# Reordering the weight sums on GpSimd and one PSUM copy on ScalarE in a fast-product FFN

## The chip, the cores and the metric

The kernel runs on one core of one Trainium2 chip. The metric is device time in microseconds of one launch, the median of several executions. The engines are named as in the profile: PE is TensorE (matmul), PEld its weight load, DVE VectorE, ACT ScalarE, POOL GpSimd, SP SyncE, which here only issues DMAs.

## The reference

One inference step of a two-layer encoder for 640 tokens (512 of a prompt, 8 times 16 of running streams), all in float32. Each layer is a half-weighted SwiGLU FFN, a mixer, and a second half-weighted FFN; a final norm ends it.

```python
def swiglu(h, w_gate, w_up, w_down):
    return (jax.nn.silu(h @ w_gate) * (h @ w_up)) @ w_down

for layer in range(DEPTH):                                # DEPTH = 2
    x = x + 0.5 * swiglu(rms_norm(x, norm_g[layer, 0]), ...)   # d_model 1024, d_ff 2816
    x = x + mixer(rms_norm(x, norm_g[layer, 1]))
    x = x + 0.5 * swiglu(rms_norm(x, norm_g[layer, 2]), ...)
```

The four FFNs are most of the work. The mixers (attention and a short convolution in layer 0, a pooling in layer 1) are not touched by the change.

## The kernel before

Activations are held transposed, features on partitions and tokens in two halves of 320 columns. Each float32 operand is split into a high part (rounded, written by ACT as `hi`) and a low part (the rest, written by DVE as `lo` = raw - hi), and every product is three matmuls: hi by hi, hi by lo, lo by hi (lines 882 to 884 in the fast part).

**Groups.** The 22 hidden tiles of an FFN go in four groups of 4, 6, 6 and 6. Group 0 uses plain products. The others compute gate and up projection with a seven-product scheme (Winograd's form of Strassen's): a 2x2 block product with 7 instead of 8 block products. For groups 1 and 2 the down projection is done in the same way, in four "fold" steps q = 0 to 3; group 3's is plain. So each FFN has 26 fast steps: six in-steps (i = 0 to 5) and four folds for group 1, the same for group 2, six in-steps for group 3. "Pass" means the ten steps of group 1 or group 2.

**One step n** loads one pair of weight tiles, four quarters: raw[0] = A11, raw[1] = A12 (first tile), raw[2] = A21, raw[3] = A22 (second tile), 512 columns each, 384 in a fold. Its seven products have slots 0 to 6. They need A11 and A12 (slots 0, 1), S1 = A21 + A22 and A22 (slots 4, 5), S2 = S1 - A11 and S3 = A11 - A21 (slots 2, 3), and S4 = A12 - S2 (slot 6).

**POOL** makes the sums (`block_and_weight_sums`, line 2390 on; `weight_sum`, line 2376, gives each in two halves of 256 or 192 columns, all recorded as line 2379, and counts `sum_done` up by one for each). S1 overwrites raw[2] in place; S2, S3, S4 go to the tile `sums`, which has one copy, so POOL waits (`fast_split`) until DVE has split the sums of the step before. The release is DVE's low split of part 3.

**Splits.** The weights of a step are split in four parts, on ACT by `fast_high(s, part)` (line 1284, recorded as line 1295) and then on DVE by `fast_low` (line 1736, recorded as line 1739), in the order 1, 2, 3, 4: part 1 is A11 and A12; part 2 is S1 and A22; part 3 is S2 and S3; part 4 is S4. Part 1 and 2 of step n+1 are split while step n is multiplied; parts 3 and 4 in step n+1 itself. TensorE waits for them with `fast_split` (line 875).

**TensorE's order** in an in-step that is not the last of its group: (n,0), (n-1,3), (n,4), (n,1), (n-1,5), (n,2), (n,6), where (n,3) means step n, slot 3. Slots 2, 3 and 5 follow slot 0 in one PSUM chain and add into what stands in its bank; so what stands there after slot 2 has to be copied away before slot 3 adds more. `in_product` (line 903) waits for `copy_done` there: line 912 for slot 3.

**Copies and gates.** ACT copies the bank after slots 0, 4 and 2 (`copy`, line 1355, recorded as line 1364). DVE adds slot 1, 6 or 3 to the copy (gate low, line 1853; gate high, line 1859; up high, line 1865), ACT applies SiLU (lines 1349, 1353), DVE multiplies gate and up (lines 1874, 1882). In groups 1 and 2 the hidden values are then the moving operand of a seven-product fold, so their differences are made too: for even i - 1 a hidden difference (DVE line 1888) that ACT then splits with `upper_split` (line 1368), for odd i - 1 three hidden sums 0, 1, 2 (DVE line 1898), split on ACT by `hidden_sum` (line 1373) and on DVE by line 1903. In a fold, DVE adds each product to x (line 1925), and slot 3 waits until slot 2 has been added (line 926).

In the code of ACT's `in_step` the flag `even` holds at i = 1, 3, 5 and `odd` at i = 2, 4 (groups 1 and 2 only), since both speak of i - 1. I call i = 1 and 3 even steps, i = 2 and 4 odd ones.

All engines' orders are written out by hand; semaphores alone tie them. SP issues loads in one queue; a weight load into a slot waits for the last sum that reads the slot (`in_free`, line 501).

Of the kernel before, what the change touches and what calls it, by code (L numbers as in the profile page):

```python
# [9 lines left out]
ALU = mybir.AluOpType  # L10
# [109 lines left out]
def step_of(index, g, i):  # L120

    return N_STEPS * index + STEPS.index(("in", g, sum(GROUPS[:g]) + i) if i < GROUPS[g] else ("out", g, i - GROUPS[g]))


def product_at(s, slot):

    return len(PRODUCT_AT) * (s // N_STEPS) + PRODUCT_AT[s % N_STEPS, slot]
# [12 lines left out]
def read_at(fast, which):  # L140


    order = ("low gate", "high up", "high gate") if fast % 6 == 5 else ("low gate", "high gate", "high up")
    return 3 * fast + order.index(which) + 1
# [20 lines left out]
def sums_at(index, g, pair, t):  # L165

    return 3 * (len(SEVEN) * 3 * index + 3 * SEVEN.index(g) + pair) + t + 1
# [12 lines left out]
def landed(n):  # L180

    return 32 * (n // 2 + 1) + (32 if n >= IN_CHUNK["mix"] + 1 else 0)
# [53 lines left out]
def build(nc, ins, outs):  # L236
# [7 lines left out]
    with ExitStack() as stack:  # L244
# [5 lines left out]
        def over(name, shape, at, dt=F32):  # L250

            return nc.alloc_sbuf_tensor_at(name, shape, dt, offset=at)
# [41 lines left out]
        sums = over("sums", [P, 3, 4 * P], arena + 30720)  # L294
# [81 lines left out]
        def sem(name):  # L376
            return keep(nc.semaphore(name))
# [46 lines left out]
        sum_done, fast_hi, fast_split = sem("sum_done"), sem("fast_hi"), sem("fast_split")  # L424
# [72 lines left out]
        def chunk_of(index, f):  # L497

            return FAST * index + f - PLAIN
# [17 lines left out]
        def split_source(s, part):  # L517

            if part in (3, 4):
                return sums[:, 0:2, 0:width_of(s)] if part == 3 else sums[:, 2:3, 0:width_of(s)]  # L520
            return step_raw(s, load_number(s))[part - 1]

        def split_target(tensor, s, part):

            slots = tensor[:].rearrange("p j t (h k) c -> p (j t h) (k c)", h=2)
            chosen = {1: slice(0, 2), 2: slice(4, 8, 3) if s % N_STEPS % 2 else slice(4, 6), 3: slice(2, 4), 4: slice(6, 7)}[part]
            return slots[:, chosen, 0:width_of(s)]
# [10 lines left out]
        def load_number(s):  # L538

            return IN_CHUNK[FFN_PHASE[s // N_STEPS]] + PLAIN + s % N_STEPS  # L540
# [21 lines left out]
        def hidden_sum_source(t):  # L562

            return psum[:, (2, 3, 1)[t], 0:HALF]
# [4 lines left out]
        def chain_bank(s, slot):  # L569

            return CHAIN_BANK[slot][s % N_STEPS % 2]
# [648 lines left out]
        def _(act):  # L1220
# [63 lines left out]
            def fast_high(s, part):  # L1284


                n = load_number(s)
                act.wait_ge(in_landed[n % 2], landed(n))
                if s % N_STEPS:
                    act.wait_ge(prod_mm, max(product_at(s - 1, slot) for slot in {1: (0, 1), 2: (4,), 3: (2, 3), 4: (6,)}[part]))  # L1290
                if part == 2 and s % N_STEPS > 1:
                    act.wait_ge(prod_mm, product_at(s - 2, 5))
                if part > 1:
                    act.wait_ge(sum_done, 4 * s + {2: 1, 3: 3, 4: 4}[part])
                act.activation(split_target(in_hi, s, part), split_source(s, part), ACT.Copy).then_inc(fast_hi, 1)  # L1295

            def block_split(name):
# [49 lines left out]
            def gate_high(fast):  # L1347
                act.wait_ge(evac_done, read_at(fast, "high gate"))
                act.activation(high_gate, high_gate, ACT.Silu).then_inc(gate_done, 1)
# [5 lines left out]
            def copy(s, fast, slot):  # L1355

                act.wait_ge(prod_mm, product_at(s, slot))
                if slot == 2:  # L1360
                    act.wait_ge(evac_done, read_at(fast, "low gate"))
                elif fast:
                    act.wait_ge(evac_done, read_at(fast - 1, {0: "high gate", 4: "high up"}[slot]))
                act.activation(second_copy if slot == 4 else first_copy, psum[:, chain_bank(s, slot), 0:HALF], ACT.Copy).then_inc(copy_done, 1)
# [5 lines left out]
            def hidden_sum(index, g, pair, t):  # L1370

                act.wait_ge(tsum_done, sums_at(index, g, pair, t))
                act.activation(ht_hi[:, t, pair], hidden_sum_source(t), ACT.Copy).then_inc(tsum_hi, 1)

            def lower_split(index, g, i):

                hidden_split(i, 0, hidden_at(index, g, i, 0), lower_of(g, i))

            def upper_split(index, g, i):

                hidden_split(i, 1, hidden_at(index, g, i, 1), hidden_high_source(g, i))

            def in_step(index, g, i):


                s, fast = step_of(index, g, i), chunk_of(index, sum(GROUPS[:g]) + i)
                last = i == GROUPS[g] - 1
                more = not last or g in SEVEN
                behind, pair = i > 0, (i - 1) // 2
                odd = g in SEVEN and behind and (i - 1) % 2  # L1390
                even = g in SEVEN and behind and (i - 1) % 2 == 0
                if behind:
                    gate_high(fast - 1)
                copy(s, fast, 0)
                if s % N_STEPS:
                    fast_high(s, 3)
                    fast_high(s, 4)
                if behind and not even:
                    upper_split(index, g, i - 1)
                if not last:  # L1400
                    copy(s, fast, 4)
                if odd:
                    hidden_sum(index, g, pair, 0)
                    hidden_sum(index, g, pair, 1)
                if more:
                    fast_high(s + 1, 1)
                gate_low(fast)
                if more and not last:
                    fast_high(s + 1, 2)
                if behind:  # L1410
                    lower_split(index, g, i - 1)
                if last:
                    copy(s, fast, 2)
                    copy(s, fast, 4)
                    if more:
                        fast_high(s + 1, 2)
                if not last:
                    copy(s, fast, 2)
                if even:
                    upper_split(index, g, i - 1)  # L1420
                if odd:
                    hidden_sum(index, g, pair, 2)

            def fold_splits(index, g):

# [204 lines left out]
            for step, (c, half) in enumerate(MIX_UNITS):  # L1630
# [7 lines left out]
                if kind == "conv":  # L1638

                    act.wait_ge(u_done, conv + 1)  # L1640
                    for dst, src in conv_views(j, half, 0):
                        last = act.activation(dst, src, ACT.Copy, scale=vec[:, V_CONV + j:V_CONV + j + 1])
# [725 lines left out]
        def _(pool):  # L2368
# [7 lines left out]
            def weight_sum(to, a, b, op, width):  # L2376

                for part in (slice(0, width // 2), slice(width // 2, width)):
                    last = pool.tensor_tensor(to[:, part], a[:, part], b[:, part], op)  # L2379
                last.then_inc(sum_done, 1)  # L2380

            def block_and_weight_sums(phase, index):

                if index == 3:
                    pool.wait_ge(rows_stored, 16 * 9)
                less(index, mix_f[1], b22_f, b12_f, "B22")
                less(index, b12_f, b12_f, b11_f, "T3")
                less(index, mix_f[0], b22_f, b12_f, "T1")
                less(index, mix_f[2], b21_f, mix_f[0], "T2")
                for i in range(N_STEPS):  # L2390
                    s = N_STEPS * index + i
                    n, width = load_number(s), width_of(s)
                    own = step_raw(s, n)
                    raw = [own[t][:, h] for t in range(2) for h in range(2)]
                    pool.wait_ge(in_landed[n % 2], landed(n))
                    weight_sum(raw[2], raw[2], raw[3], ALU.add, width)
                    if i == 0:
                        pool.wait_ge(block_lo, 7 * index + BLOCKS.index("B21") + 1)
                    if s:
                        pool.wait_ge(fast_split, 4 * (s - 1) + 3)  # L2400
                    pool.wait_ge(sum_done, 4 * s + 1)
                    weight_sum(sums[:, 0], raw[2], raw[0], ALU.subtract, width)
                    pool.wait_ge(sum_done, 4 * s + 2)
                    weight_sum(sums[:, 1], raw[3], sums[:, 0], ALU.subtract, width)
                    if s:
                        pool.wait_ge(fast_split, 4 * (s - 1) + 4)
                    weight_sum(sums[:, 2], raw[1], sums[:, 0], ALU.subtract, width)
# [88 lines left out]
```

## Time and profile before

| what | value |
|---|---|
| median of 3 executions | 1995.59 us (1994.91 to 1997.72) |
| profiled execution | 1997.72 us, one of these three |
| its span, first to last instruction | 1995.9 us |
| PE busy | 1985.7 us (99%) |
| DVE busy | 1427.7 us (72%) |
| ACT busy | 930.6 us (47%) |
| POOL busy | 897.1 us (45%) |
| mean granted TensorE clock | 0.999 |

A matmul of 320 columns is shown with 0.31 us, but the next begins 0.15 us after it: matmuls are pipelined and their ends are modelled. So "busy" hides short pauses of TensorE; they show as larger distances between the starts of matmuls in the timeline. Idle time of the other engines costs nothing by itself.

### The profile page before, as it was taken

To read this page: it belongs to the slowest core of one execution; us is meant where nothing else is said; L and a number is where in the kernel's file an instruction comes from. 1 tells how busy PE (TensorE), PEld (TensorE's weight loads), DVE (VectorE), ACT (ScalarE), POOL (GpSimd) and SP (SyncE) were. 2 spreads that over 40 slices of the span, in tenths; PEclk is the share of its full clock that TensorE was granted. 3 is DMA by queue.
4 is the path that set the end of the run, shared out by engine and by line. 5 is a ranking of instruction groups with operands and counts; after the bars stand their busy time and mean duration, and the time that the engine had idled before them with its cause. 6 is when DMAs were issued, how large, how long until landed. Compare 5 with 4: busy or idle time off the path is not lost.

```text
span 1995.9 us, 35101 instructions
## 1 busy us (share of the span) xinstructions
PE 1985.7 (99%) x13462; PEld 1959.7 (98%) x13462; DVE 1427.7 (72%) x2327; ACT 930.6 (47%) x1642; POOL 897.1 (45%) x979
## 2 busy tenths in 40 slices
PE   9999999999999999999999999999999999999998
PEld 8999999999999999999999999999999999999998
DVE  5778687764766667868767668778767866878665
ACT  6345454543444435445455345354545535455443
POOL 2556666602000055666660336666721355666640
PEclk9999999999999999999999999999999999999999
DMA  6232324323222223232432222322432223232412
GB/s 160 75 85 64 106 70 116 96 59 89 71 68 65 54 74 85 65 106 69 117 101 75 64 64 75 96 80 83 109 108 69 67 59 84 70 106 64 120 39 85
DMA packets 312853, 165.28 MB, mean 83 GB/s; under 512 B 15539, under 2 KB 310271, under 8 KB 312688
## 3 DMA queue, kind: packets, MB, share of 16 engines
q1 hardware_dynamic: 307840, 157.31, 28.6%
q0 software_dynamic: 2672, 4.65, 1.0%
q8 instruction: 109, 1.79, 0.4%
q10 hardware_dynamic: 2176, 1.07, 0.2%
q14 instruction: 56, 0.46, 0.1%
HBM read 159.01 MB, written 4.00 MB: 82 GB/s over the span
## 4 chain that ended last, share of the span: by engine, by line
PE 85%; DVE 8%; issue 3%; ACT 2%; POOL 1%; DMA 0%; SPq 0%; ACTq 0%; DVEq 0%
PE psum L882 16%; PE psum L883 16%; PE psum L884 15%; PE psum L733 12%; PE psum L735 11%; PE psum L734 11%; DVE in_lo L1739 3%; DVE f_lo L1907 1%; POOL sums L2379 1%; DVE psum L1898 1%; ACT in_hi L1295 1%; PE psum L1182 1%; DVE ht_lo L1903 1%; DVE psum L1859 1%; PE psum L795 0%
## 5 line engine op out<-in xcount | busy, mean ns | idle before, releaser
L2379 POOL TENSOR_TENSOR sums<-in_raw,sums 128x256 f32<-128x256 f32 (+1 forms) x416 | 434.6, 1074 | 12.1 <-DVE in_lo L1739 4.0
L2379 POOL TENSOR_TENSOR sums<-in_raw 128x256 f32<-128x256 f32 (+1 forms) x208 | 184.4, 906 | 437.8 <-DVE in_lo L1739 385.4
L882 PE MATMUL psum<-xg_hi,in_hi 128*128 128x320 f32 x1152 | 356.8, 310 | 1.8 <-DVE psum L1859 1.8
L884 PE MATMUL psum<-xg_hi,in_lo 128*128 128x320 f32 x1152 | 356.0, 309 | 0.0
L883 PE MATMUL psum<-xg_lo,in_hi 128*128 128x320 f32 x1152 | 355.9, 309 | 0.0
L1739 DVE TENSOR_TENSOR in_lo<-in_raw,in_hi 128x1024 fp32r<-128x1024 f32 (+1 forms) x208 | 275.1, 1324 | 47.3 <-ACT in_hi L1295 47.0
L882 PE MATMUL psum<-mix_hi,in_hi 128*128 128x320 f32 x864 | 267.8, 310 | 0.0
L883 PE MATMUL psum<-mix_lo,in_hi 128*128 128x320 f32 x864 | 267.0, 309 | 0.0
L884 PE MATMUL psum<-mix_hi,in_lo 128*128 128x320 f32 x864 | 267.0, 309 | 0.0
L1295 ACT ACTIVATE in_hi<-in_raw 128x1024 fp32r<-128x1024 f32 (+1 forms) x208 | 205.1, 992 | 116.4 <-PE psum L884 116.3
L733 PE MATMUL psum<-xg_hi,in_hi 128*128 128x320 f32 x800 | 252.9, 316 | 0.2
L734 PE MATMUL psum<-xg_lo,in_hi 128*128 128x320 f32 x800 | 247.6, 309 | 0.0
L735 PE MATMUL psum<-xg_hi,in_lo 128*128 128x320 f32 x800 | 247.5, 309 | 0.0
L1295 ACT ACTIVATE in_hi<-sums 128x1024 fp32r<-128x1024 f32 (+1 forms) x208 | 154.9, 790 | 151.3 <-PE psum L884 127.0
L882 PEld LDWEIGHTS psum<-xg_hi,in_hi 128*128 128x128 f32 x1152 | 216.2, 188 | 3.9 <-DVE psum L1859 3.9
L883 PEld LDWEIGHTS psum<-xg_lo,in_hi 128*128 128x128 f32 x1152 | 216.3, 188 | 0.0
L884 PEld LDWEIGHTS psum<-xg_hi,in_lo 128*128 128x128 f32 x1152 | 216.3, 188 | 0.0
L1739 DVE TENSOR_TENSOR in_lo<-sums,in_hi 128x1024 fp32r<-128x1024 f32 (+1 forms) x208 | 190.1, 944 | 30.0 <-ACT in_hi L1295 27.5
L733 PE MATMUL psum<-f_hi,f_out_hi 128*128 128x320 f32 x640 | 198.7, 310 | 0.3
L735 PE MATMUL psum<-f_hi,f_out_lo 128*128 128x320 f32 x640 | 197.8, 309 | 0.0
L734 PE MATMUL psum<-f_lo,f_out_hi 128*128 128x320 f32 x640 | 197.8, 309 | 0.0
L2379 POOL TENSOR_TENSOR in_raw<-in_raw 128x256 f32<-128x256 f32 (+1 forms) x208 | 168.7, 830 | 20.8 <-DMA in_raw<-in_ffn_w_up 20.8
(267 smaller groups left out, 4509.6 us busy)
## 6 DMA issues: line engine op xcount, KB each, us to landing
in_raw<-in_ffn_w_gate SPq DMA_DIRECT2D x87, 512.0 KB, 4.0
in_raw<-in_ffn_w_up SPq DMA_DIRECT2D x86, 512.0 KB, 5.3
in_raw<-in_ffn_w_down SPq DMA_DIRECT2D x64, 384.0 KB, 4.2
out_raw<-in_ffn_w_down SPq DMA_DIRECT2D x32, 384.0 KB, 3.6
out_raw<-in_ffn_w_down SPq DMA_DIRECT2D x32, 256.0 KB, 2.9
in_raw<-in_mix_w_in SPq DMA_DIRECT2D x14, 512.0 KB, 4.7
out<-y_nat SPq DMA_DIRECT2D x5, 512.0 KB, 3.4
in_raw<-in_mix_w_in SPq DMA_DIRECT2D x8, 256.0 KB, 4.5
```

The lines of the kernel that those rows point to most:

```text
L733: pe.matmul(dst, w_hi, v_hi, start=first, stop=False)
L734: pe.matmul(dst, w_hi, v_lo, start=False, stop=False)
L735: return pe.matmul(dst, w_lo, v_hi, start=False, stop=last)
L882: pe.matmul(dst, w_hi[:, k], v_hi, start=k == 0 and slot in (0, 1, 4), stop=False, skip_group_check=True)
L883: pe.matmul(dst, w_hi[:, k], v_lo, start=False, stop=False, skip_group_check=True)
L884: end = pe.matmul(dst, w_lo[:, k], v_hi, start=False, stop=k == wide - 1, skip_group_check=True)
L1182: last = pe.matmul(dst[:, at:at + matrix.shape[1]], rows, matrix, start=(q == 0), stop=(q == len(parts) - 1), skip_group_check=True)
L1295: act.activation(split_target(in_hi, s, part), split_source(s, part), ACT.Copy).then_inc(fast_hi, 1)
L1739: dve.tensor_tensor(split_target(in_lo, s, part), split_source(s, part), split_target(in_hi, s, part).bitcast(F32), ALU.subtract).then_inc ...
L1859: dve.tensor_tensor(high_gate, psum[:, chain_bank(s, 6), 0:HALF], first_copy, ALU.add).then_inc(evac_done, 1)
L1898: dve.tensor_tensor(hidden_sum_source(t), a, b, ALU.subtract).then_inc(tsum_done, 1)
L2379: last = pool.tensor_tensor(to[:, part], a[:, part], b[:, part], op)
```

## The change

Two edits, with a third line that follows from them.

On POOL, the sum S3 is made directly as A11 - A21 instead of A22 - S2, which has the same value. It has to read raw[2] before S1 overwrites it, so it now comes first, and it writes to `sums`, so it comes behind the release by DVE. S1, S2 and S4 follow. S1 stood ahead of the release before. S3 is now the first of a step's four counts of `sum_done`, S1 the second, S2 the third, S4 the fourth, and ACT's split of part p waits for count 4s + p: part 2 now for two sums instead of one.

On ACT, in in-steps other than a group's last, the copy of slot 2 moves behind `upper_split` (even steps) or behind the split of hidden sum 2 (odd steps).

```diff
@@ ACT, fast_high
                 if part > 1:
-                    act.wait_ge(sum_done, 4 * s + {2: 1, 3: 3, 4: 4}[part])
+                    act.wait_ge(sum_done, 4 * s + part)
@@ ACT, in_step
-                if not last:
-                    copy(s, fast, 2)
                 if even:
                     upper_split(index, g, i - 1)
                 if odd:
                     hidden_sum(index, g, pair, 2)
+                if not last:
+                    copy(s, fast, 2)
@@ POOL, block_and_weight_sums
                     pool.wait_ge(in_landed[n % 2], landed(n))
-                    weight_sum(raw[2], raw[2], raw[3], ALU.add, width)
                     if i == 0:
                         pool.wait_ge(block_lo, 7 * index + BLOCKS.index("B21") + 1)
                     if s:
                         pool.wait_ge(fast_split, 4 * (s - 1) + 3)
+                    weight_sum(sums[:, 1], raw[0], raw[2], ALU.subtract, width)
                     pool.wait_ge(sum_done, 4 * s + 1)
+                    weight_sum(raw[2], raw[2], raw[3], ALU.add, width)
+                    pool.wait_ge(sum_done, 4 * s + 2)
                     weight_sum(sums[:, 0], raw[2], raw[0], ALU.subtract, width)
-                    pool.wait_ge(sum_done, 4 * s + 2)
-                    weight_sum(sums[:, 1], raw[3], sums[:, 0], ALU.subtract, width)
+                    pool.wait_ge(sum_done, 4 * s + 3)
                     if s:
                         pool.wait_ge(fast_split, 4 * (s - 1) + 4)
                     weight_sum(sums[:, 2], raw[1], sums[:, 0], ALU.subtract, width)
```

POOL's instructions of the second fast step of the first FFN, before. `in_raw<-in_raw` is S1, `sums<-in_raw` S2, then S3 and S4; each in two halves; in brackets the semaphores waited for.

```order
L2379 TENSOR_TENSOR in_raw<-in_raw 128x256 [waits in_landed1]
L2379 TENSOR_TENSOR in_raw<-in_raw 128x256
L2379 TENSOR_TENSOR sums<-in_raw 128x256 [waits sum_done,fast_split]
L2379 TENSOR_TENSOR sums<-in_raw 128x256
L2379 TENSOR_TENSOR sums<-in_raw,sums 128x256 [waits sum_done]
L2379 TENSOR_TENSOR sums<-in_raw,sums 128x256
L2379 TENSOR_TENSOR sums<-in_raw,sums 128x256 [waits fast_split]
L2379 TENSOR_TENSOR sums<-in_raw,sums 128x256
```

The same step now; the first `sums<-in_raw` is S3, the second S2.

```order
L2379 TENSOR_TENSOR sums<-in_raw 128x256 [waits fast_split,in_landed1]
L2379 TENSOR_TENSOR sums<-in_raw 128x256
L2379 TENSOR_TENSOR in_raw<-in_raw 128x256 [waits sum_done]
L2379 TENSOR_TENSOR in_raw<-in_raw 128x256
L2379 TENSOR_TENSOR sums<-in_raw 128x256 [waits sum_done]
L2379 TENSOR_TENSOR sums<-in_raw 128x256
L2379 TENSOR_TENSOR sums<-in_raw,sums 128x256 [waits fast_split,sum_done]
L2379 TENSOR_TENSOR sums<-in_raw,sums 128x256
```

S1 has moved behind the wait for `fast_split` and behind one other sum.

ACT in even step i = 1 of group 1 (first FFN), the difference: `t<-psum` by line 1364 is copy 2, the first `f_hi<-psum` by line 1368 the lower split, the second the upper split; line 1349 is the SiLU of the high gate in the step after.

```order
 L1295 ACTIVATE in_hi<-in_raw 128x1024 [waits prod_mm,sum_done,in_landed0]
-L1368 ACTIVATE f_hi<-psum 128x320 [waits hidden_done]
-L1364 ACTIVATE t_51<-psum 128x320 [waits evac_done,prod_mm]
-L1368 ACTIVATE f_hi<-psum 128x320 [waits hidden_done]
+L1368 ACTIVATE f_hi<-psum 128x320 [waits hidden_done] x2
+L1364 ACTIVATE t_51<-psum 128x320 [waits evac_done,prod_mm]
 L1349 ACTIVATE psum<-psum 128x320 [waits evac_done]
```

Copy 2 now waits, in ACT's queue, for the upper split.

ACT in odd step i = 2: `ht_hi<-psum` by line 1373 is the split of hidden sum 2.

```order
 L1368 ACTIVATE f_hi<-pair_low 128x320 [waits hidden_done]
-L1364 ACTIVATE t_51<-psum 128x320 [waits evac_done,prod_mm]
-L1373 ACTIVATE ht_hi<-psum 128x320 [waits tsum_done]
+L1373 ACTIVATE ht_hi<-psum 128x320 [waits tsum_done]
+L1364 ACTIVATE t_51<-psum 128x320 [waits evac_done,prod_mm]
 L1349 ACTIVATE psum<-psum 128x320 [waits evac_done]
```

Copy 2 now waits for the split of hidden sum 2. The orders of TensorE, DVE and SP are unchanged.

## Rows read from the trace of the kernel before

**Rows 1.** The page: span, busy time of each engine, granted TensorE clock by slice.

```profile
span 1995.9 us, 35101 instructions
...
PE 1985.7 (99%) x13462; PEld 1959.7 (98%) x13462; DVE 1427.7 (72%) x2327; ACT 930.6 (47%) x1642; POOL 897.1 (45%) x979
...
PEclk9999999999999999999999999999999999999999
```

**Rows 2.** Waits of TensorE (engine, line, waited for: us in total, times, longest us).

```profile
PE psum L882 <- DVE psum L1859: 1.8, 8, 0.2
```

**Rows 3.** Timeline around 145.9 us (start, us, engine, line, op, tiles, count [idle <-releaser]).

```profile
145.43 0.31 PE L884 MATMUL psum<-mix_hi,in_lo 128*128 128x320 f32 x1
...
145.43 0.49 DVE L1859 TENSOR_TENSOR psum<-psum,t 128x320 f32<-128x320 f32 x1
...
145.97 0.41 PE L882 MATMUL psum<-xg_hi,in_hi 128*128 128x320 f32 x1 [0.23 <-DVE psum L1859]
```

**Rows 4.** Timeline, even step i = 1 (and POOL alone in step 0).

```profile
110.72 2.83 POOL L2379 TENSOR_TENSOR sums<-in_raw,sums 128x256 f32<-128x256 f32 x4
...
123.58 1.83 POOL L2379 TENSOR_TENSOR sums<-in_raw 128x256 f32<-128x256 f32 x2 [8.63 <-DVE in_lo L1739]
125.48 4.80 POOL L2379 TENSOR_TENSOR sums<-in_raw,sums 128x256 f32<-128x256 f32 x4
...
126.55 1.06 ACT L1295 ACTIVATE in_hi<-in_raw 128x1024 fp32r<-128x1024 f32 x1 [0.41 <-PE psum L884]
...
127.64 1.35 DVE L1739 TENSOR_TENSOR in_lo<-in_raw,in_hi 128x1024 fp32r<-128x1024 f32 x1
...
129.49 0.50 DVE L1888 TENSOR_TENSOR psum<-pair_even,psum 128x320 f32<-128x320 f32 x1
...
130.02 0.44 ACT L1368 ACTIVATE f_hi<-psum 128x320 fp32r<-128x320 f32 x1 [1.42 <-DVE psum L1888]
...
131.49 0.31 PE L882 MATMUL psum<-mix_hi,in_hi 128*128 128x320 f32 x1
```

**Rows 5.** Timeline, odd step i = 2.

```profile
137.67 4.41 POOL L2379 TENSOR_TENSOR sums<-in_raw,sums 128x256 f32<-128x256 f32 x4
...
143.81 0.31 PE L882 MATMUL psum<-mix_hi,in_hi 128*128 128x320 f32 x1
...
144.03 0.48 DVE L1898 TENSOR_TENSOR psum<-pair_low,psum 128x320 f32<-128x320 f32 x1
...
144.55 0.44 ACT L1373 ACTIVATE ht_hi<-psum 128x320 fp32r<-128x320 f32 x1 [1.84 <-DVE psum L1898]
```

**Rows 6.** Timeline, odd step i = 4, and fold q = 3.

```profile
168.95 0.31 PE L882 MATMUL psum<-mix_hi,in_hi 128*128 128x320 f32 x1
...
169.54 0.44 ACT L1373 ACTIVATE ht_hi<-psum 128x320 fp32r<-128x320 f32 x1 [1.69 <-DVE psum L1898]
...
215.27 4.79 POOL L2379 TENSOR_TENSOR sums<-in_raw,sums 128x256 f32<-128x256 f32 x4
...
215.64 1.07 ACT L1295 ACTIVATE in_hi<-in_raw 128x1024 fp32r<-128x1024 f32 x1 [0.34 <-PE psum L884]
...
218.69 0.48 DVE L1925 SCALAR_TENSOR_TENSOR x<-psum,x 128x320 f32<-128x320 f32 x1
...
219.71 0.31 PE L882 MATMUL psum<-ht_hi,in_hi 128*128 128x320 f32 x1
```

**Rows 7.** Timeline of DVE: low splits of one size without and with POOL.

```profile
174.83 0.96 DVE L1739 TENSOR_TENSOR in_lo<-in_raw,in_hi 128x768 fp32r<-128x768 f32 x1
...
179.15 1.38 DVE L1739 TENSOR_TENSOR in_lo<-in_raw,in_hi 128x768 fp32r<-128x768 f32 x1 [1.36 <-ACT in_hi L1295]
```

**Rows 8.** Timeline, group 3, step i = 2.

```profile
364.27 0.44 ACT L1368 ACTIVATE f_hi<-psum 128x320 fp32r<-128x320 f32 x1 [0.39 <-DVE psum L1882]
364.60 0.43 ACT L1364 ACTIVATE t<-psum 128x320 f32<-128x320 f32 x1
...
367.76 0.31 PE L882 MATMUL psum<-mix_hi,in_hi 128*128 128x320 f32 x1
```

## The prediction

> **What bounds the kernel now.** I read the page first: TensorE busy 99% of a span of 1995.9 us, nothing else above 72% [rows 1]. The profiled execution took 1997.72 us, 1.8 us beside its span. The clock is at its upper level throughout [rows 1]. The list of waits then gives TensorE one recurring wait, 8 times: matmul line 882 behind DVE's line 1859 [rows 2]. The 1.8 us there understate it, as matmul ends are modelled: in the timeline matmuls start 0.15 us apart and "take" 0.31. At the wait, starts stand 0.54 us apart, so 0.40 are lost, and 0.1 more at the restart (the row is 0.41, not 0.31) [rows 3]. That is 0.5 us in each of 8 passes (4 FFNs, groups 1 and 2). Two smaller losses stand where a group turns to its down projection: a late DVE low split there took 1.38 us [rows 7]. All such waits together are below 1 us a pass, so below 8 us can be gained. What can be lost is read from slack: for each moved instruction, when is its result wanted next?
>
> I write (n, slot) for a product; a product is 12 matmuls, 1.76 us, or 9 in a fold, 1.32 us. A pass is six in-steps i = 0 to 5, then four folds q = 0 to 3. "Copy 2" is ACT's copy of slot 2's PSUM bank; (n,3) adds into that bank, so TensorE waits for copy 2 before (n,3).
>
> **The change part by part.** No instruction is added or removed; the same eight POOL halves run per step.
>
> *Sum wait (POOL).* Today S1 = A21+A22 is made when the raw tile has landed, long before DVE's part-3 low split of the step before lets POOL overwrite the sums. Now the direct difference A11-A21 stands first behind that release, and S1 second. Part 2 of the next step's weights waits for S1.
>
> *Even steps, i = 1 and 3 [rows 4].* POOL is released at 123.58; its first pair takes 1.83 us, to 125.41. The next pair begins at 125.48. Alone a POOL half takes 0.71 us (2.83 for four), but beside DVE's two low splits four take 4.80: 1.97 more, about 0.98 per DVE instruction. One falls into S1: 1.42 + 0.98 = 2.4, so S1 is ready at 127.9. ACT's part-2 high split, which now starts at 126.55, starts at 127.95 and ends at 129.0. DVE's part-2 low split (127.64 today) can start then, but finds POOL's next pair under way until 129.4; with 1.07 us behind that it ends near 130.45, against 129.00 today. The lower split, the hidden difference (129.49 today) and ACT's upper split (130.02 today) keep their distance to it: 1.45 later, so 131.48 for ACT. Copy 2, today ahead of the hidden difference, now stands behind the upper split: such a pair on ACT starts 0.33 apart and lasts 0.44 each [rows 8], so the copy ends at 131.48+0.33+0.44 = 132.25. TensorE wants (1,3) at 131.49; it restarts 0.05 us after a release (145.92 to 145.97 [rows 3]). Stall 0.8 and 0.1 for the restart: 0.9 us. Bounds: without the S1 delay the copy ends at 130.02+0.33+0.44 = 130.8, no stall; with both POOL pairs wholly ahead of DVE, 1.3. I take 0.9 twice, 1.8.
>
> By the Trainium skill, SBUF — State Buffer, section "SBUF: two separate sides", the port pair of DVE and GpSimd is "an exclusive lock, not a bandwidth split", held for the whole instruction. By that the DVE split would cost POOL its whole 1.2 us, not 0.98 [rows 4], and the term would be 1.1 each, 3 us more for the kernel. I take the row.
>
> *Odd steps, i = 2 and 4 [rows 5, 6].* Copy 2 now stands behind ACT's hidden sum 2, which starts at 144.55, since DVE makes that sum at 144.03 at the end of a chain without a gap. S1 is just in time here (137.67 + 4.41/2 = 139.9, when ACT gets to it anyway, its SiLU being late in these steps), so I add nothing for it. Copy 2 then ends at 144.55+0.33+0.44 = 145.32, TensorE goes on at 145.37; it wants (2,3) at 143.81. Stall 1.56+0.1 = 1.65. The old stall at (3,4) goes: DVE's gate instruction still ends at 145.92, and (3,4) now starts after 147.2. Net 1.15. At i = 4 the hidden sum is at 169.54 and (4,3) at 168.95: 169.54+0.77+0.05-168.95 = 1.41, and 0.1: 1.5. Here no old stall goes. Bounds for both together: 2.1 (DVE's chain 0.3 us quicker in each) and 3.0; I take 2.65. Behind a late copy 2 on ACT stand only the gate's SiLU and the next copy 0, both wanted later. These stalls add up: each chain starts from the product before, (n-1,3), so a stall moves chain and demand alike.
>
> *Folds [rows 6].* In q = 3, POOL's second pair starts at 215.27 and meets a DVE split: S1 ready at 217.7 (215.27+2.4). ACT's part-2 split, at 215.64 today, ends at 218.8. DVE's part-2 split waits for POOL's next pair (until 219.2) and ends at 220.25; the fold of slot 2, at 218.69 today, ends at 220.65. TensorE wants (9,3) at 219.71. Stall 1.0+0.1 = 1.1. In q = 1 and 2 the tiles are narrower (192) and the same working comes out within 0.1 us of the demand, so I take 0.1 each. Sum 1.3, bounds 0.7 and 2.2.
>
> *Relief.* TensorE's stalls at the group's turn come from DVE's 1.38 us split, 0.4 above the 0.96 of its size without POOL beside it [rows 7]. That POOL work is today's S1 pair, which will be past by then. I take back 0.35, bounds 0 and 0.6.
>
> *Costs nothing:* group 3 has neither kind of move; S1's delay of 1.4 us meets 2.7 us of slack there (copy 2 at 364.60 ends at 365.03, (n,3) at 367.76 [rows 8]). SP's weight loads wait for a step's last sum, 1.4 us later now; a step lasts 12.3 us and the tile is wanted two steps on. The same holds in the folds (9.2 us). What is exposed if that cover were gone is at most those 1.4 us per step.
>
> **Sum:** 1.8 + 2.65 + 1.3 - 0.35 = 5.4 us a pass, 8 passes: 43 us. From the profiled execution's 1997.7 that is 2041; this execution was the slowest of three, 2.1 us above the median 1995.59, so against the median 2038.5. All low bounds: 0 + 2.1 + 0.7 - 0.6 = 2.2 a pass, 18 us; all high: 2.6 + 3.0 + 2.2 = 7.8, 62 us.
>
> **The rivals.**
> (1) *Only the copy's move costs.* POOL's S1 hides because its pair runs at 0.71 a half while DVE is idle, and even steps and folds stay free. For: ACT's start in the even step is only 1.4 us ahead of S1. Against: 0.8 of overshoot in each. Time: 8 x 2.65 less relief, 18 to 21 us: 2016.
> (2) *Stalls grow.* The pushed DVE work also delays (n,4) or the folds of q = 1, 2. For: DVE is gapless in odd steps. Against: chain and demand shift alike. All high bounds: 2058.
> (3) *Faster.* The mechanism is the wait of rows 3: copy 2 out of ACT's way lets hidden sum 2 and the upper split start sooner, and DVE's gate instruction gets through. Price: 8 x 0.5 to 0.95, 4 to 7.6 us, so 1990. It decides if ACT were busy when DVE's result arrives; but ACT idles 1.4 to 1.8 us ahead of both [rows 4, 5], so they cannot start sooner.
> (4) *No change:* copy 2 is not wanted where I say, and the other slack holds: 1996.
> (5) *Clock.* TensorE's many short stalls lower its clock. If one product after each of some 7 stalls a pass ran at the 1.2 GHz level instead of 2.4, 1.76 us more each, it would add 8 x 7 x 1.76 = 99 us: 2137. Against: the present stalls and the gaps of the attention stage leave the granted clock at 9 tenths or more in every slice [rows 1].
> The Trainium skill, TensorE: Matmul & The Clock Gate, section "A second HAM failure mode: psum-queue depth-cycling", describes such micro-idling between matmul groups as able to re-throttle the engine; no row here shows it.
>
> **How the numbers follow.** Forecast (both mechanisms) 0.70, rival 1 0.12, rival 2 0.08, rival 3 0.03, rival 4 0.05, rival 5 0.02. Time 2038. The range reaches 2018 at the low end, to near rival 1, and 2052 at the high end, between the forecast and rival 2. About 0.2% (4 us) is what a measurement can tell from none: faster 0.03, same 0.05, slower 0.92.
>
> **What would show it.** In the profile after: TensorE waits for ACT's copy (line 1364) ahead of line 882 with the mixed tiles as moving operand, two to four a pass, 1.5 to 1.7 us in odd steps and 0.8 in even ones; the wait for line 1859 gone; one wait a pass for the fold's line 1925 of about 1 us; ACT's part-2 split waiting for POOL in even steps. Wrong if (n,3) is not held by copy 2, if ACT never waits for POOL, or if the clock falls.

## The result and the profile after

| | before | after |
|---|---|---|
| median | 1995.44 us (4 runs) | 2046.05 us (4 runs, 2044.79 to 2048.06) |
| ratio | | 1.0252, 95% interval 1.0234 to 1.0270 |
| profiled execution, its span | 1997.72, 1995.9 us (one of the four) | 2044.41, 2042.5 us (a fifth) |

The change makes the kernel 2.5% slower, 50.6 us, with an interval of about 47 to 54. The forecast was 2038, in a range of 2018 to 2052.

The page after, where it answers to [rows 1]:

```profile
span 2042.5 us, 35204 instructions
...
PE 1993.6 (98%) x13462; PEld 1957.1 (96%) x13462; DVE 1431.2 (70%) x2327; ACT 927.1 (45%) x1642; POOL 889.3 (44%) x979
```

TensorE's 13462 matmuls are the same, and the clock row reads as the one of before; the span is longer. What is new stands in the waits of TensorE (same columns as [rows 2]):

```profile
PE psum L882 <- ACT t L1364: 33.6, 32, 1.4
PE psum L882 <- DVE x L1925: 7.1, 8, 0.9
```

The wait for DVE's line 1859 is gone. In its place are 32 waits for ACT's copy (line 1364), 4 in each of 8 passes, and 8 for DVE's fold (line 1925), one a pass. As before, the list gives less than the whole, since matmul ends are modelled. The full loss is read from the starts of the matmuls: they stand 0.147 us apart wherever nothing is awaited, and every excess is lost time. Summed over the fast steps it is 2.1 us per FFN before and 14.3 to 14.6 after; the difference of the four sums is 49 us, against the 50.6 of the medians.

The profiled spans differ by 46.6 us only. The missing 3 us lie ahead of the code touched. The first fast product, before and after:

```profile
108.61 0.31 PE L882 MATMUL psum<-xg_hi,in_hi 128*128 128x320 f32 x1
```

```profile
105.73 0.31 PE L882 MATMUL psum<-xg_hi,in_hi 128*128 128x320 f32 x1
```

The profiled execution of before was the slowest of its kernel and reached this point 2.9 us later; in every other profile of this study it comes at 105.7 to 106.3. 46.6 + 2.9 = 49.5.

**An even step after (i = 1)**, to be read against [rows 4], 2.9 us earlier in the span and with each POOL sum in a row of its own:

```profile
120.76 1.76 POOL L2379 TENSOR_TENSOR sums<-in_raw 128x256 f32<-128x256 f32 x2 [8.10 <-DVE in_lo L1739]
122.60 2.42 POOL L2379 TENSOR_TENSOR in_raw<-in_raw 128x256 f32<-128x256 f32 x2
125.10 1.43 POOL L2379 TENSOR_TENSOR sums<-in_raw 128x256 f32<-128x256 f32 x2
...
125.14 1.06 ACT L1295 ACTIVATE in_hi<-in_raw 128x1024 fp32r<-128x1024 f32 x1 [1.88 <-POOL in_raw L2379]
...
126.23 1.38 DVE L1739 TENSOR_TENSOR in_lo<-in_raw,in_hi 128x1024 fp32r<-128x1024 f32 x1 [1.40 <-ACT in_hi L1295]
...
128.12 0.50 DVE L1888 TENSOR_TENSOR psum<-pair_even,psum 128x320 f32<-128x320 f32 x1
...
128.65 0.44 ACT L1368 ACTIVATE f_hi<-psum 128x320 fp32r<-128x320 f32 x1 [2.13 <-DVE psum L1888]
128.98 0.43 ACT L1364 ACTIVATE t<-psum 128x320 f32<-128x320 f32 x1
...
129.46 0.41 PE L882 MATMUL psum<-mix_hi,in_hi 128*128 128x320 f32 x1 [0.69 <-ACT t L1364]
```

POOL makes S3 first, then S1 in 2.42 us, and ACT's part-2 split (125.14) starts right behind it; its idle bracket names POOL. DVE's part-2 split, the hidden difference, the upper split, copy 2 and the product (1,3) follow in the order that the forecast gave them. The bracket of the last row shows the stall; from the starts it is 0.95 us.

**An odd step after (i = 2)**, against [rows 5]:

```profile
138.34 1.38 DVE L1739 TENSOR_TENSOR in_lo<-in_raw,in_hi 128x1024 fp32r<-128x1024 f32 x1
139.65 0.48 DVE L1882 TENSOR_TENSOR pair_low<-psum,gate_low 128x320 f32<-128x320 f32 x1
...
140.18 0.41 PE L882 MATMUL psum<-xg_hi,in_hi 128*128 128x320 f32 x1
...
142.28 0.48 DVE L1898 TENSOR_TENSOR psum<-pair_low,psum 128x320 f32<-128x320 f32 x1
...
142.80 0.44 ACT L1373 ACTIVATE ht_hi<-psum 128x320 fp32r<-128x320 f32 x1 [2.17 <-DVE psum L1898]
143.13 0.43 ACT L1364 ACTIVATE t<-psum 128x320 f32<-128x320 f32 x1
...
143.62 0.41 PE L882 MATMUL psum<-mix_hi,in_hi 128*128 128x320 f32 x1 [1.42 <-ACT t L1364]
...
143.67 0.49 DVE L1859 TENSOR_TENSOR psum<-psum,t 128x320 f32<-128x320 f32 x1
...
145.47 0.31 PE L882 MATMUL psum<-xg_hi,in_hi 128*128 128x320 f32 x1
```

The split of hidden sum 2 starts at 142.80, copy 2 behind it at 143.13, and (2,3) at 143.62, 1.67 us late with the restart. DVE's gate add (143.67 to 144.16) is now long over when (3,4) starts at 145.47, so the old stall is gone. The row at 140.18 is one that the forecast lacked: (3,0) starts 0.05 us behind the end of DVE's `pair_low` (139.65 + 0.48) and loses 0.15. Ahead of it stands DVE's split of part 1 (138.34), 1.38 us long. Before the change it was shorter:

```profile
140.21 1.26 DVE L1739 TENSOR_TENSOR in_lo<-in_raw,in_hi 128x1024 fp32r<-128x1024 f32 x1
```

**Fold q = 3 after**, against [rows 6]:

```profile
217.34 2.42 POOL L2379 TENSOR_TENSOR in_raw<-in_raw 128x256 f32<-128x256 f32 x2
...
219.87 1.06 ACT L1295 ACTIVATE in_hi<-in_raw 128x1024 fp32r<-128x1024 f32 x1 [2.51 <-POOL in_raw L2379]
...
220.96 1.39 DVE L1739 TENSOR_TENSOR in_lo<-in_raw,in_hi 128x1024 fp32r<-128x1024 f32 x1 [1.40 <-ACT in_hi L1295]
...
222.28 0.48 DVE L1925 SCALAR_TENSOR_TENSOR x<-psum,x 128x320 f32<-128x320 f32 x1
...
222.81 0.42 PE L882 MATMUL psum<-ht_hi,in_hi 128*128 128x320 f32 x1 [0.88 <-DVE x L1925]
```

S1 ends at 219.76, ACT's split starts 0.11 later, DVE's split behind that, and the fold of slot 2 (222.28) ends just ahead of (9,3): 1.15 us lost.

### The profile page after: what moved, and what is told of

It is laid out like the page before. It is cut to its first block, busy times and chain, and to the rows that moved or that the text cites. A ratio compares the mean times of both kernels' runs of the same rounds, so it can differ in the third digit from the quotient of the medians.

```text
span 2042.5 us, 35204 instructions
## 1 busy us (share of the span) xinstructions
PE 1993.6 (98%) x13462; PEld 1957.1 (96%) x13462; DVE 1431.2 (70%) x2327; ACT 927.1 (45%) x1642; POOL 889.3 (44%) x979
## 4 chain that ended last, share of the span: by engine, by line
PE 75%; DVE 11%; POOL 5%; ACT 4%; issue 3%; DMA 0%; ACTq 0%; SPq 0%; POOLq 0%; DVEq 0%
PE psum L882 13%; PE psum L883 12%; PE psum L884 12%; PE psum L733 12%; PE psum L735 11%; PE psum L734 11%; DVE in_lo L1739 6%; ACT in_hi L1295 3%; POOL in_raw L2379 3%; POOL sums L2379 2%; DVE f_lo L1907 1%; DVE psum L1898 1%; ACT t L1364 1%; PE psum L1182 1%; DVE ht_lo L1903 1%
## 5 line engine op out<-in xcount | busy, mean ns | idle before, releaser
L2379 POOL TENSOR_TENSOR sums<-in_raw 128x256 f32<-128x256 f32 (+1 forms) x416 | 343.4, 845 | 517.6 <-DVE in_lo L1739 446.8
L2379 POOL TENSOR_TENSOR sums<-in_raw,sums 128x256 f32<-128x256 f32 (+1 forms) x208 | 219.6, 1075 | 8.1
L2379 POOL TENSOR_TENSOR in_raw<-in_raw 128x256 f32<-128x256 f32 (+1 forms) x208 | 212.9, 1044 | 8.1
L882 PEld LDWEIGHTS psum<-mix_hi,in_hi 128*128 128x128 f32 x864 | 162.2, 188 | 42.0 <-ACT t L1364 42.0
```

Of the source, the lines that this page charges most:

```text
L882: pe.matmul(dst, w_hi[:, k], v_hi, start=k == 0 and slot in (0, 1, 4), stop=False, skip_group_check=True)
```

## The experiments

No run leaves any of the work out. The table gives what TensorE loses at each place of a pass, in us, worked out from the starts of matmuls in each profile; the eight passes agree within 0.05 at nearly every place, so one number stands for them. "Turn of the group" is (5,5) and (6,1), where the in-steps end and the folds begin. Losses of some 0.06 us at (5,2) and (7,0) are mostly left out, so a sum can be up to 0.15 low.

| place | before | forecast | after | copy_only | sums_only | sums_copy_even | s1_behind_release |
|---|---|---|---|---|---|---|---|
| (1,3) even | 0 | 0.9 | 0.95 | 0 | 0 | 0.96 | 0 |
| (2,3) odd | 0 | 1.65 | 1.67 | 1.65 | 0 | 0 | 1.67 |
| (3,0) | 0 | 0 | 0.15 | 0 | 0.25 | 0.15 | 0.15 |
| (3,3) even | 0 | 0.9 | 0.95 | 0 | 0 | 1.24 | 0 |
| (3,4) | 0.49 | 0 | 0 | 0 | 0.51 | 0.52 | 0 |
| (4,3) odd | 0 | 1.5 | 1.67 | 1.51 | 0 | 0 | 1.67 |
| (4,4) and (5,0) | 0 | 0 | 0.16 | 0 | 0.51 | 0.15 | 0.15 |
| folds q = 1, 2, 3 | 0 | 1.3 | 1.58 | 0 | 1.58 | 1.58 | 0 |
| turn of the group | 0.56 | 0.2 | 0 | 0.12 | 0.16 | 0.23 | 0 |
| sum | 1.05 | 6.45 | 7.13 | 3.28 | 3.0 | 4.8 | 3.64 |

**ACT's half alone: copy_only.**

```diff
 ACT, in_step (POOL and fast_high as before)
-                if not last:
-                    copy(s, fast, 2)
                 if even:
                     upper_split(index, g, i - 1)
                 if odd:
                     hidden_sum(index, g, pair, 2)
+                if not last:
+                    copy(s, fast, 2)
```

> ACT's half of the change alone: POOL's sums stay as before. My theory (copy 2 late behind the hidden split in odd steps): TensorE stalls 1.67 us at (2,3) and about 1.5 at (4,3) of each pass, the 0.5 at (3,4) goes, about 0.5 of the turn's stalls goes, and even steps and folds have no stall, since there the copy ends 0.7 us ahead of the demand. 2.2 us a pass, 8 passes: 17 to 18 us, so 2013 us. Rival (the two edits simply add, each carrying half of the 50 us): 2020 us, with stalls in even steps too. Rival (POOL and DVE contending is what costs, not ACT's order): under 1998 us.

Measured: 2013.46 us against 1995.31, ratio 1.0091 (1.0076 to 1.0106), 18.2 us. TensorE waits for ACT's copy 16 times, twice a pass:

```profile
PE psum L882 <- ACT t L1364: 21.0, 16, 1.4
```

Even steps are free of stalls. Both rivals fall: the edit does not act in even steps, and it costs far more than nothing. The two odd stalls stand where the working put them, to within 0.02 us. The turn's loss falls from 0.56 to 0.12, though POOL is as before. POOL's S1 pair and DVE's part-2 split there, which overlapped before the change (the split took 1.38 us, [rows 7]), now follow each other:

```profile
178.25 1.16 POOL L2379 TENSOR_TENSOR in_raw<-in_raw 128x192 f32<-128x192 f32 x2
...
179.47 0.96 DVE L1739 TENSOR_TENSOR in_lo<-in_raw,in_hi 128x768 fp32r<-128x768 f32 x1 [2.00 <-ACT in_hi L1295]
```

**POOL's half alone: sums_only.**

```diff
 ACT, in_step, against the changed kernel (POOL and fast_high as changed)
+                if not last:
+                    copy(s, fast, 2)
                 if even:
                     upper_split(index, g, i - 1)
                 if odd:
                     hidden_sum(index, g, pair, 2)
-                if not last:
-                    copy(s, fast, 2)
```

> POOL's half of the change alone: the copy stays where it was before. My theory: S1's lateness alone reaches TensorE only in the folds (0.2, 0.2 and 1.15 us a pass); in even steps the upper split is late but no copy stands behind it. The 0.5 at (3,4) and the 0.5 at the turn stay. 1.6 us a pass and at most 0.15 more at (3,0): 13 us, so 2008.5 us. Rival (port contention between POOL and DVE after the reorder is the main cost): 25 us or more, 2020 us and up, with most of the 6 us a pass present. Rival (S1's lateness is hidden everywhere): 1996 us.

Measured: 2012.14 us, ratio 1.0083 (1.0066 to 1.0100), 16.8 us; I had said 13. The waits of TensorE:

```profile
PE psum L882 <- DVE x L1925: 7.1, 8, 0.9
PE psum L882 <- DVE psum L1859: 1.9, 8, 0.2
PE psum L882 <- DVE pair_low L1882: 1.4, 8, 0.2
```

The fold's waits are those of the full change, to the hundredth, and no even step stalls at slot 3, as expected. What I missed is at two kinds of place. (3,0), (4,4) and (5,0) lose 0.76 us a pass together, 6.1 us in all; at (3,0) and (5,0) TensorE waits for `pair_low`, DVE's hidden low, which runs late in odd steps (the list has only the longer one, at (5,0)). The turn's stalls shrank from 0.56 to 0.16, which gives 3.2 us back. Both rivals fall: the total lies well under 20 and well over nothing. So DVE and POOL getting in each other's way does not bring back most of the 6 us a pass, as that rival had it. It is inside the mechanism all the same: in the fold q = 3 above, POOL's late S1 pair takes 2.42 us beside DVE's split.

The two halves add to 18.2 + 16.8 = 35 us; the change costs 50.6. The 15.6 us between them should be the even steps, 2 x 0.95 a pass, 8 passes: 15.2. By the table the other places nearly cancel: the change loses 0.16 more at (4,3) than the halves together and 0.35 less at (4,4) and (5,0), and the halves relieve the turn by 0.84 together, where only 0.56 was to be had.

**The change with the copy moved in even steps only: sums_copy_even.**

```diff
 ACT, in_step, against the changed kernel
+                if not last and not even:
+                    copy(s, fast, 2)
                 if even:
                     upper_split(index, g, i - 1)
                 if odd:
                     hidden_sum(index, g, pair, 2)
-                if not last:
+                if not last and even:
                     copy(s, fast, 2)
```

> The change with ACT's copy moved in even steps only; in odd steps it stays ahead of hidden sum 2. My theory: the even stalls (0.95 each at (1,3) and (3,3)) need both edits and stay; the folds' 1.6 stays; the odd stalls 1.67 at (2,3) and (4,3) go and the 0.5 at (3,4) comes back. 1.9 + 1.6 = 3.5 us a pass, to 3.8 with small ones: 28 to 30 us, so 2024 us. Rival (even stalls come from the copy's move alone): the same time, but then copy_only shows them too. Rival (the even stalls are an echo of the odd ones in the step before): no even stalls, 2009 us.

Measured: 2026.46 us, ratio 1.0157 (1.0142 to 1.0173). The even stalls stay with no odd stall before them:

```profile
PE psum L882 <- ACT t L1364: 13.4, 16, 1.0
...
129.90 0.42 PE L882 MATMUL psum<-mix_hi,in_hi 128*128 128x320 f32 x1 [0.71 <-ACT t L1364]
```

So they are no echo of the odd ones, and since neither half alone shows them, they need both edits: POOL makes the upper split late, and ACT's new order makes the copy wait for it. At (3,3) the stall is 1.24, more than the 0.95 of the full change. My reading, which no run tests by itself: an odd stall ahead gives POOL and DVE time to catch up against TensorE, which the full change has and this kernel has not; (1,3), with no odd step ahead, is the same in both. These 0.29 a pass are 2.3 of the 2.5 us over my 2024.

**S1 behind the release but first: s1_behind_release.**

```diff
 POOL, block_and_weight_sums (ACT's copy moved as in the change)
                     pool.wait_ge(in_landed[n % 2], landed(n))
-                    weight_sum(raw[2], raw[2], raw[3], ALU.add, width)
                     if i == 0:
                         pool.wait_ge(block_lo, 7 * index + BLOCKS.index("B21") + 1)
                     if s:
                         pool.wait_ge(fast_split, 4 * (s - 1) + 3)
+                    weight_sum(raw[2], raw[2], raw[3], ALU.add, width)
                     pool.wait_ge(sum_done, 4 * s + 1)
```

> ACT's copy moved as in the change; on POOL S1 stands behind the release by DVE, but first there, and S3 is A22-S2 as before. My theory: what hurts is S1's second place (S3's pair ahead of it, and with it DVE's split in S1's middle). With S1 first it is ready about 1.9 us behind the release, 125.4 in the trace of before, ahead of ACT's 126.55: no even stalls, no fold stalls, the rest as with the copy's move alone: 2013 us (2.2 us a pass). Rival (any place behind the release is too late): the even stalls of 0.95 and the folds' 1.6 us stay, 2040 us or more.

Measured: 2015.99 us, ratio 1.0104 (1.0089 to 1.0119). POOL and ACT in even step i = 1:

```profile
121.19 1.76 POOL L2379 TENSOR_TENSOR in_raw<-in_raw 128x256 f32<-128x256 f32 x2 [8.22 <-DVE in_lo L1739]
...
124.10 1.06 ACT L1295 ACTIVATE in_hi<-in_raw 128x1024 fp32r<-128x1024 f32 x1 [0.41 <-PE psum L884]
...
127.57 0.44 ACT L1368 ACTIVATE f_hi<-psum 128x320 fp32r<-128x320 f32 x1 [1.84 <-DVE psum L1888]
127.90 0.43 ACT L1364 ACTIVATE t<-psum 128x320 f32<-128x320 f32 x1
```

S1 is ready at 122.95, ACT takes it at 124.10 and waited for TensorE, not POOL (its bracket), as before the change. No even stall, no fold stall. So what hurts is not that S1 stands behind the release, but that it stands second there, behind S3's pair. The 2.5 us above copy_only are (3,0), (5,0) and the 0.16 more at (4,3), less 0.12 at the turn: with S1 behind the release, POOL's four pairs of an odd step are all 256 wide also at i = 4.

Standing second costs S1 twice: it starts one pair later, and there it meets DVE's split, which makes its own pair 2.42 us long; S2's pair right behind it takes 1.43. No run separates the two. An estimate from the rows of i = 1: ACT's part-2 split starts 1.47 us later than before (125.14, against 126.55 less the 2.88 us by which the trace of before lags), and copy 2, moved, would have 0.7 us to spare (130.8 against 131.49 in the prediction). Without the 0.98 us of the meeting the delay would be some 0.5 us, less than that slack. So the later place alone would probably not stall the even steps; it needs the meeting with DVE's split too.

**Versions meant to beat both.** The kernel before loses 1.05 us a pass itself. Two edits to it were tried.

gate_first moves one DVE instruction:

```diff
 DVE, in_step
                 if behind:
                     gate_high(s - 1, fast - 1)
+                    if g in SEVEN and i > 2 and (i - 2) % 2:
+                        hidden_sum_low(index, g, (i - 2) // 2, 2)
                     up_high(s - 1, fast - 1, g, i - 1)
...
                 if even:
                     upper_split(index, g, i - 1)
-                if odd:
-                    hidden_sum_low(index, g, pair, 2)
```

> The kernel before, with one DVE instruction moved: the low split of hidden sum 2 goes behind the high gate's add of the next step, so that the add fills DVE's 0.5 us of waiting for ACT. If the wait that the kernel before shows at (3,4) is DVE's order, as I read it, the add ends near 144.9 instead of 145.92 and the 0.5 us a pass goes: 4 us faster, 1991.3 us. Rival (the stall is due to copy 2's place on ACT, which the tested change attacked): no gain, 1995.3 us. Rival (the moved split is wanted at once, or up high slips behind it): slower by up to 4 us.

Measured: 1988.33 us, ratio 0.9963 (0.9950 to 0.9975): 7 us faster, where 4 were expected. DVE and TensorE around (3,4), with POOL's S1 pair and DVE's part-2 split at the turn last:

```profile
141.42 0.48 DVE L1898 TENSOR_TENSOR psum<-pair_low,psum 128x320 f32<-128x320 f32 x1
141.82 0.49 DVE L1859 TENSOR_TENSOR psum<-psum,t 128x320 f32<-128x320 f32 x1
142.41 0.49 DVE L1903 TENSOR_TENSOR ht_lo<-psum,ht_hi 128x320 fp32r<-128x320 f32 x1
...
142.97 0.31 PE L882 MATMUL psum<-xg_hi,in_hi 128*128 128x320 f32 x1
...
174.82 1.16 POOL L2379 TENSOR_TENSOR in_raw<-in_raw 128x192 f32<-128x192 f32 x2
...
176.04 0.96 DVE L1739 TENSOR_TENSOR in_lo<-in_raw,in_hi 128x768 fp32r<-128x768 f32 x1 [2.00 <-ACT in_hi L1295]
```

Gate add (line 1859), then the split (line 1903); DVE's pause behind the hidden sum has gone. The add ends at 142.31, and (3,4) starts on the beat at 142.97. The further 3 us are at the turn: everything runs earlier against TensorE there, POOL's S1 pair is over before DVE's part-2 split, which takes 0.96 instead of 1.38 [rows 7], and the turn's loss falls from 0.56 to 0.12. That is nearly all that is left in a pass.

turn_wait adds one wait:

```diff
 POOL, block_and_weight_sums, ahead of S1
+                    if STEPS[i][0] == "out" and STEPS[i - 1][0] == "out" and STEPS[i - 2][0] == "in":
+                        pool.wait_ge(fast_split, 4 * (s - 1) + 2)
                     weight_sum(raw[2], raw[2], raw[3], ALU.add, width)
```

> The kernel before, with one wait more on POOL: at a group's turn the sum S1 of the second fold waits for DVE's part-2 split of the first. If POOL's S1 pair beside that split (1.38 us there, 0.96 alone) makes the turn's two stalls, 0.2 at (5,5) goes and 0.34 at (6,1) falls to about 0.1: 0.45 us a pass, 3.6 us faster, 1991.8 us. Rival (the turn's stalls are paced by TensorE's own products): no change, 1995.3 us.

Measured: 1991.46 us, ratio 0.9979 (0.9969 to 0.9988), 3.9 us faster. POOL's held pair and the split that it used to meet:

```profile
176.43 0.96 DVE L1739 TENSOR_TENSOR in_lo<-in_raw,in_hi 128x768 fp32r<-128x768 f32 x1 [1.37 <-ACT in_hi L1295]
...
177.53 1.98 POOL L2379 TENSOR_TENSOR in_raw<-in_raw 128x192 f32<-128x192 f32 x2 [1.65 <-DVE in_lo L1739]
```

With POOL held back by its new wait the split takes 0.96 us, and seven of eight passes have no stall at the turn. So the turn's stalls came from that pair, and were not paced by TensorE.

both_better has both edits.

> Both of the preceding edits to the kernel before. They act at different places of a pass, so the gains should add: 0.95 us a pass, 7.5 us, 1987.8 us, 0.4% under the kernel before. Rival (what is won at (3,4) only brings the turn's stalls back larger, since DVE and ACT are then nearer to TensorE): the gain stays at 4 us, 1991 us.

Measured: 1988.20 us, ratio 0.9958 (0.9945 to 0.9972), no different from gate_first. The gains do not add, since gate_first removes most of the turn's loss by itself. In four of the eight passes TensorE loses 0.57 us at slot 1 of the first fold, waiting for DVE's line 1907:

```profile
PE psum L882 <- DVE f_lo L1907: 1.2, 4, 0.3
```

The rival named the turn, but the gain did not fall to 4 us. The stalled passes differ from the others in one thing that the trace shows. POOL's held S1 pair and DVE's low split of the sums begin some 0.6 us apart in both, so that POOL's second half and DVE's split come at nearly the same time, and one of them is held up. First a pass without the stall, then one with it:

```profile
177.29 1.98 POOL L2379 TENSOR_TENSOR in_raw<-in_raw 128x192 f32<-128x192 f32 x2 [2.28 <-DVE in_lo L1739]
...
177.86 0.95 DVE L1739 TENSOR_TENSOR in_lo<-sums,in_hi 128x768 fp32r<-128x768 f32 x1
```

```profile
821.58 1.16 POOL L2379 TENSOR_TENSOR in_raw<-in_raw 128x192 f32<-128x192 f32 x2 [2.29 <-DVE in_lo L1739]
...
822.15 1.41 DVE L1739 TENSOR_TENSOR in_lo<-sums,in_hi 128x768 fp32r<-128x768 f32 x1
```

Where DVE's split is long (1.31 to 1.41 us), TensorE stalls; where POOL's pair is, it does not. The one pass of turn_wait that stalls at the turn has the long split too (1.32 us). So holding POOL back puts its pair beside the next split; what decides which of the two is held up is open. gate_first is the version to keep: 0.4% under the kernel before and 2.8% under the changed one.

## Why the prediction was right, point by point

- *TensorE bounds, and little can be gained.* Right, and more sharply than said: removing nearly all of the old waits gave 7 us, inside the "below 8".
- *Odd steps.* Right in place, releaser and direction. (2,3): 1.65 forecast, 1.67 measured. (4,3): 1.5 forecast, 1.67 measured. This is the term mis-sized: I took DVE's chain at i = 4 over from before, where POOL's last pair was S1 of a fold's narrow tile. Behind the release that pair belongs to an in-step and is wide. copy_only, where it stays narrow, has 1.51; s1_behind_release, where it is wide, has 1.67. DVE's line 1907 beside that pair takes 0.89 us in the one and 1.03 in the other.
- *The old stall at (3,4) goes.* Right: 0 in every kernel with odd stalls ahead of it, 0.5 in the two without.
- *Even steps.* Right: 0.9 forecast, 0.95 measured, and S1's pair took the 2.4 us that were worked out for it. That S1's delay is needed stood in the low bound; that the copy's move is needed too was only implied. The runs show both.
- *DVE and POOL at once.* Taken from the row, 0.98 us of delay for POOL, the even term came to 0.9, and the runs gave 0.95. The Trainium skill, SBUF — State Buffer, section "SBUF: two separate sides", has the lock held for the whole instruction; the prediction's estimate by that was 1.1. The trace agrees that the one holds up the other (POOL's pair takes 2.42 us beside a DVE split, 1.43 where it is first), but the row was the better guide to how long.
- *S1 "just in time" in odd steps, nothing added.* Right at slot 3, but the step missed what else hangs on DVE in an odd step: its split of part 1 takes 1.38 us where it took 1.26, hidden low comes 0.12 later, and (3,0) and (5,0) lose 0.15 each. 2.5 us for the kernel that no term of the sum held. (0.05 of each is the wait, 0.1 the restart.)
- *Folds.* Right in place, slightly low: 1.15 for q = 3 (1.1 forecast) and 0.22 each for q = 1, 2 (0.1 each). A restart costs 0.1 even when the wait is 0.1, which I counted only for q = 3.
- *Relief at the turn.* Right in direction, too small: 0.56 was lost before, all of it goes; I took 0.35. The reason that I gave, S1's pair being past by then, is one of two: sums_only has 0.40 of the relief, and copy_only, where S1's pair is where it was, has 0.44, since its odd stalls move DVE's split behind that pair. Either is enough, so the relief says little for the reason.
- *Costs nothing.* Right: group 3 has no loss above 0.06 us at any product, and the waits of TensorE in the fast steps name no load.
- *The baseline.* The sum was taken against the profiled execution and lowered by 2.1 us for the median. The sum itself was 43 us; measured in the losses 49. The misses are 0.17 + 0.1 (odd and even stalls) + 0.3 + 0.28 a pass, less 0.2 of relief: 0.65, 5 us of the 6.
- *Rivals.* Rival 1 (only the copy's move costs) is the time of copy_only, 2013, and not of the change; S1 does not hide. Rival 3 had the mechanism of the old stall wrong, as argued: it was DVE's order, and gate_first shows it. Rival 5: the granted clock stays at 9 tenths or more in every slice with 40 listed waits of this kind in place of 8.

## What to carry to other kernels

An instruction moved behind another in an in-order queue inherits everything that one waits for; before such a move, find who wants its result and subtract the two times in the trace. Two edits can each cost nothing at a place and stall it together, when one delays what the other has just put in the way: here 16 of 50 us. And where the busiest engine waits a little for a chain, look for a pause inside that chain that another instruction, already runnable, could fill; that gave the larger of the two gains here.

## What was not expected of the hardware

- In this kernel a stall of TensorE costs 0.1 us more than the wait: the first matmul after one is listed with 0.41 instead of 0.31 us, and the next start is 0.25 instead of 0.147 us away. A wait of 0.05 us at (3,0) thus cost 0.15.
- The start of the program is not the same in each execution. In the profile of before TensorE's first product matmuls start 0.27 us apart, after the change and in the other runs 0.15:

```profile
11.41 0.47 PE L735 MATMUL psum<-xg_hi,in_lo 128*128 128x320 f32 x1
11.68 0.47 PE L733 MATMUL psum<-xg_hi,in_hi 128*128 128x320 f32 x1
```

```profile
9.48 0.31 PE L734 MATMUL psum<-xg_lo,in_hi 128*128 128x320 f32 x1
9.63 0.31 PE L735 MATMUL psum<-xg_hi,in_lo 128*128 128x320 f32 x1
```

The page of the profile lists the clock at its upper level in both stretches, so what set the pace there stays open. The slower pace of before begins ahead of these matmuls, at 5.4 us, and ends at 14.2 us; by then the kernel before lags by 2.8 us, 0.5 of them at a wait for the load of `x_nat`. A clock at its lower level in that stretch would fit the spacing, but the page lists none. The code of this stretch is the same in both kernels and the matmuls up to 5.4 us start at the same times, so it is not due to the change.
